# Modulation rows summed in groups, and the second block's head preparation, weight splits and transitions rearranged

### Which function is being tuned?

```python
def rmsnorm_2(x, g):
    xf = x.astype(jnp.float32)
    y = xf * lax.rsqrt(jnp.mean(xf * xf, axis=-1, keepdims=True) + NORM_EPS)
    return (y * g.astype(jnp.float32)).astype(x.dtype)
...
def first_block(x, ...):
    for l in range(DEPTH):
        h = rmsnorm(x, attn_norm[l])
        c_q, c_kv, k_r, q_d, k_d, v_d = jnp.split(h @ w_in[l], split_at, axis=-1)
        o_a = mla_mixer(c_q, c_kv, k_r, ...)
        ...
        o_b = dilated_attention(q_d, k_d, v_d, rel_bias)
        x = x + jnp.concatenate([o_a, o_b], axis=-1) @ w_out[l]
        x = x + conv_ffn(rmsnorm(x, ffn_norm[l]), w_up[l], conv_w[l], conv_b[l], w_down[l])
...
def second_block(x, c, ctx, c_ctx, w_mod, b_mod, ...):
    for i in range(DEPTH):
        last = i == DEPTH - 1
        mod_x = (jax.nn.silu(c) @ w_mod[i] + b_mod[i])[:, None, :]
        mod_c = (jax.nn.silu(c_ctx) @ w_mod[i] + b_mod[i])[None, None, :]
        sh1, sc1, ga1, sh2, sc2, ga2 = jnp.split(mod_x, 6, axis=-1)
        ...
        hx = rmsnorm_2(x, g_pre_mix[i]) * (1.0 + sc1) + sh1
        hc = rmsnorm_2(ctx, g_pre_mix[i]) * (1.0 + csc1) + csh1
        px = hx @ w_in[i]
        pc = hc @ (w_in[i][:, K0:F0] if last else w_in[i])
        kc = rmsnorm_2(pc_kv[..., :KV_W].reshape(B, C, N_KV_HEADS, HEAD_DIM), g_k[i])
        q = rope2d(rmsnorm_2(px[..., Q0:K0].reshape(B, L, N_Q_HEADS, HEAD_DIM), g_q[i]), ang_r, ang_c)
        k = rope2d(rmsnorm_2(px[..., K0:V0].reshape(B, L, N_KV_HEADS, HEAD_DIM), g_k[i]), ang_r, ang_c)
        attn_x = blocked_attention(q, concat([kc, k]), concat([vc, v]))
        four_x = fourier_mix(px[..., F0:H0], w_fourier[i])
        hy_x = hyena_mix(px[..., H0:], ...)
        x = x + ga1 * rmsnorm_2(concat([attn_x, four_x, hy_x]) @ w_out[i], g_post_mix[i])
        if not last:
            ...
        fx = rmsnorm_2(x, g_pre_ffn[i]) * (1.0 + sc2) + sh2
        x = x + ga2 * rmsnorm_2(conv_ffn_2(fx, w_up[i], ...), g_post_ffn[i])
        ...
    return x
```

### Which lines change?

The rows of several chunks are gathered in one `mrow`: each chunk's products place their rows at lines of their own, by a shifted window of `csil`, the first chunk of a group is copied, later ones are added, and the four products with a wider `fold` (24 columns) run once for each group, of which there are 7 (`TURNED`). Chunks 9 and 11 of the second layer's modulation go from the transitions into pairs of the first layer's attention. In the second block the heads' squares are taken tile by tile behind the projections; the last layer's heads take one root and one inverse where there were two, and both row tiles are rotated by the same six operations. The output weights' low parts are made within the attention's pairs. In the transitions a weight's split changes its place among the norms, and the last layer has other counts of `keep_clock`. Besides (not shown) `ones` moves to a place that is reused, `rot` is larger, one split follows the first block's attention on ScalarE, and split counts and one load ahead of the second block move by a piece or two.

```diff
-        MOD2 = [{"start": [0], "heads": [1], "pairs": {0: 2, 2: 3, 4: 4, 6: 5, 8: 6, 10: 7}, "ffn": [8, 9], "end": [10, 11]},
+        MOD2 = [{"start": [0], "heads": [1], "pairs": {0: 2, 1: 3, 3: 4, 4: 5, 6: 6, 7: 7, 9: 9, 10: 11}, "ffn": [8], "end": [10]},
                 {"start": [], "heads": [], "pairs": {}, "ffn": [], "end": []}]
+
+        TURNED = [[(0, 1, 2, 3), (4,), (5, 6, 7, 8, 9, 10), (11,)], [(0, 1, 2, 3, 4, 5, 6, 7, 9, 11), (8,), (10,)]]
+        LAST = {(l, g[-1]): (g[0], g[-1] + 1) for l in range(L) for g in TURNED[l]}
+        FIRST = {(l, g[0]) for l in range(L) for g in TURNED[l]}
+        BEHIND = {(l, c): b for l in range(L) for g in TURNED[l] for b, c in zip(g, g[1:])}
+
+        S_ROWS = {(0, 5), (1, 0)}
...
-                        ins = mm(b[32 * k:32 * k + 32, :], csil[:, 4 * h + k, :], w[:, k, :], h == 0, h == 1)
+                        o = 22 + 32 * (4 * h + k) - 2 * c
+                        ins = mm(b[32 * k:32 * k + 32, :], csil[:, o:o + 32], w[:, k, :], h == 0, h == 1)
...
             def modulation_col(l, c, kind="V"):
+                if (l, c) not in LAST:
+                    return
                 pe.wait_ge(FREE[kind], at(kind + "_free", "modrow", l, c))
                 b = open_("V", "modcol", l, c)
                 for k in range(4):
-                    ins = mm(b[:, 2 * k:2 * k + 2], mrow[:, k * P:(k + 1) * P], fold[:, :])
+                    ins = mm(b[:, 24 * k:24 * k + 24], mrow[:, k * P:(k + 1) * P], fold[:, :])
...
-                keep_clock("V", 12 if last else 0)
+                keep_clock("V", 4 if last else 0)
...
-                to_features2(ph + ("ffn",), range(nt), MOD2[l]["ffn"], (0, 5) if last else (0, 6, 0, 2))
+                to_features2(ph + ("ffn",), range(nt), MOD2[l]["ffn"], (2, 1) if last else (0, 6, 0, 2))
...
                 normalise2(nph, nt - 2, xn4[:, nt - 2, :])
-                splits_to(first, 0)
+                if nt == 4:
+                    splits_to(first, 0)
                 normalise2(nph, nt - 1, xn4[:, nt - 1, :])
+                if nt == 2:
+                    splits_to(first, 0)
...
-                    if p in early[1]:
+                    if p < n and p in early[1]:
                         splits_to(early[0], p - early[1][0])
...
+                    if p >= n and p in early[1]:
+                        splits_to(early[0], p - early[1][0])
...
             def modulation_row(l, c):
                 v.wait_ge(V_full, at("V_full", "modrow", l, c))
-                v.tensor_copy(mrow[:, :], bank("V", "modrow", l, c)).then_inc(V_free, told("V_free", "modrow", l, c))
+                b = bank("V", "modrow", l, c)
+                if (l, c) in FIRST:
+                    v.tensor_copy(mrow[:, :], b).then_inc(V_free, told("V_free", "modrow", l, c))
+                    return
+                kind = "S" if (l, BEHIND[l, c]) in S_ROWS else "V"
+                v.wait_ge(FREE[kind], at(kind + "_free", "modrow", l, BEHIND[l, c]))
+                v.tensor_tensor(mrow[:, :], mrow[:, :], b, ALU.add).then_inc(V_free, told("V_free", "modrow", l, c))
             def modulation_col(l, c):
+                if (l, c) not in LAST:
+                    return
+                a, z = LAST[l, c]
                 v.wait_ge(V_full, at("V_full", "modcol", l, c))
-                m = COL["b_mod_2"] + 48 * l + 4 * c
-                v.tensor_tensor(modc[:, l, :, 4 * c:4 * c + 4], bank("V", "modcol", l, c)[:, 0:8].rearrange("p (m v) -> p v m", v=2),
-                                colp[:, m:m + 4].unsqueeze(1).to_broadcast([P, 2, 4]), ALU.add).then_inc(V_free, told("V_free", "modcol", l, c))
+                m = COL["b_mod_2"] + 48 * l
+                v.tensor_tensor(modc[:, l, :, 4 * a:4 * z].rearrange("p v (c k) -> p v c k", k=4),
+                                bank("V", "modcol", l, c)[:, 0:96].rearrange("p (k c v) -> p v c k", k=4, v=2)[:, :, a:z, :],
+                                colp[:, m + 4 * a:m + 4 * z].rearrange("p (c k) -> p c k", k=4).unsqueeze(1).to_broadcast([P, 2, z - a, 4]),
+                                ALU.add).then_inc(V_free, told("V_free", "modcol", l, c))
...
-                hyena_low(0)
                 if not last:
+                    hyena_low(0)
                     hyena_gate(1)
-                v.wait_ge(head_squares, at("head_squares", ph))
-                parts = [(0, nt, 0, 10)] + ([(2, 4, 8, 10)] if last else [])
-                heads_of = lambda a, t0, t1, h0, h1_: a[:, 0:40].rearrange("p (t h) -> p t h", t=4)[:, t0:t1, h0:h1_]
-                for t0, t1, h0, h1_ in parts:
-                    v.tensor_reduce(heads_of(hx, t0, t1, h0, h1_), sqb[:, t0:t1, h0:h1_, :], AX_X, ALU.add).then_inc(head_sums, told("head_sums", ph, t0))
-                if not last:
-                    hyena_low(1)
-                for t0, t1, h0, h1_ in parts:
-                    n, nh = t1 - t0, h1_ - h0
-                    h_ = heads_of(hr, t0, t1, h0, h1_)
-                    v.wait_ge(head_roots, at("head_roots", ph))
-                    inverse(h_, heads_of(hx, t0, t1, h0, h1_), heads_of(hroot, t0, t1, h0, h1_))
-                    x = bqk[:, t0:t1, h0:h1_, :]
-                    v.tensor_tensor(x, x, h_.unsqueeze(3).to_broadcast([P, n, nh, HD]), ALU.mult).then_inc(vector_step, step())
-                    v.wait_ge(vector_step, steps[0])
-                    for j, hs in ((0, (0, 8)), (1, (8, 10))):
-                        if hs[0] >= h0:
-                            x = bqk[:, t0:t1, hs[0]:hs[1], :]
-                            v.wait_ge(gains_in, at("gains_in", l))
-                            v.tensor_tensor(x, x, gq2[:, j, :].unsqueeze(1).unsqueeze(1).to_broadcast([P, n, hs[1] - hs[0], HD]), ALU.mult).then_inc(vector_step, step())
-                    v.wait_ge(vector_step, steps[0])
-                for t in range(NT):
-                    x = bqk[:, t, :, :].rearrange("p h (a m r) -> p h a m r", a=2, m=2)
-                    c, s = (cs2[:, i, t, :].rearrange("p (a r) -> p a r", a=2).unsqueeze(1).to_broadcast([P, 10, 2, 16]) for i in range(2))
-                    tmp = [rot[:, 320 * i:320 * i + 320].rearrange("p (h a r) -> p h a r", h=10, a=2) for i in range(4)]
-                    if t:
-                        v.wait_ge(vector_step, steps[0])
-                    ins = rotate(x[:, :, :, 0, :], x[:, :, :, 1, :], (c, s, c, s), tmp)
-                    if t == 0:
-                        ins.then_inc(vector_step, step())
+                for t in range(4):
+                    h0 = 0 if t < nt else 8
+                    v.wait_ge(head_squares, at("head_squares", ph, t))
+                    v.tensor_reduce(hx[:, 10 * t + h0:10 * t + 10], sqb[:, t, h0:10, :], AX_X, ALU.add).then_inc(head_sums, told("head_sums", ph, t))
+                hyena_low(0 if last else 1)
+                v.wait_ge(head_roots, at("head_roots", ph))
+                inverse(hr[:, 0:40], hx[:, 0:40], hroot[:, 0:40])
+                h_ = hr[:, 0:40].rearrange("p (t h) -> p t h", t=4)
+                for t0, t1, h0 in ((0, nt, 0), (2, 4, 8)):
+                    if h0 and not last:
+                        continue
+                    x = bqk[:, t0:t1, h0:10, :]
+                    v.tensor_tensor(x, x, h_[:, t0:t1, h0:10].unsqueeze(3).to_broadcast([P, t1 - t0, 10 - h0, HD]), ALU.mult).then_inc(vector_step, step())
+                v.wait_ge(vector_step, steps[0])
+                v.wait_ge(gains_in, at("gains_in", l))
+                for j, t1, h0, h1_ in ((0, nt, 0, 8), (1, 4, 8, 10)):
+                    x = bqk[:, 0:t1, h0:h1_, :]
+                    v.tensor_tensor(x, x, gq2[:, j, :].unsqueeze(1).unsqueeze(1).to_broadcast([P, t1, h1_ - h0, HD]), ALU.mult).then_inc(vector_step, step())
+                v.wait_ge(vector_step, steps[0])
+                x = bqk[:, 0:NT, :, :].rearrange("p t h (a m r) -> p t h a m r", a=2, m=2)
+                c, s = (cs2[:, i, :, :].rearrange("p t (a r) -> p t a r", a=2).unsqueeze(2).to_broadcast([P, NT, 10, 2, 16]) for i in range(2))
+                tmp = [rot[:, 640 * i:640 * i + 640].rearrange("p (t h a r) -> p t h a r", t=NT, h=10, a=2) for i in range(4)]
+                ins = rotate(x[:, :, :, :, 0, :], x[:, :, :, :, 1, :], (c, s, c, s), tmp)
                 ins.then_inc(gqa_heads, told("gqa_heads", ph))
...
-                splits_to(first_piece[ph, "out", 0])
...
-                attention(ph, units2[l], 1, MOD2[l]["pairs"])
+                attention(ph, units2[l], 1, MOD2[l]["pairs"], early=(first_piece[ph, "out", 0], (2, 3, 4) if last else (0, 1)))
...
-                    if i:
-                        ac.wait_ge(V_full, at("V_full", "modcol", 1, cs[i - 1]))
                     copy(mrow[:, :], bank("S", "modrow", 1, cs[i])).then_inc(S_free, mark("S_free", "modrow", 1, cs[i]))
                 for t in range(nt):
                     for h in range(1 if what == "out" else 0, 2):
+                        if (t, h) == (nt - 1, 1):
+                            splits_to(first, 0)
```

(79 more changed lines are left out.)

### What does the profiler show before the change?

The page is one execution under the profiler, slowest core; times in us unless marked ns, Lnnn a source line. Parts: engine busy times, 40 slices in busy tenths (PEclk is TensorE's granted clock), DMA queues, the critical chain, the costliest instruction groups (busy, mean ns, idle before and its releaser), DMA issues.

```text
span 1712.5 us, 22853 instructions
## 1 busy us (share of the span) xinstructions
PE 1643.1 (96%) x8638; PEld 1315.0 (77%) x8638; DVE 1106.4 (65%) x1820; ACT 835.2 (49%) x1524; POOL 263.8 (15%) x321
## 2 busy tenths in 40 slices
PE   8998999999999999999899999999999998999998
PEld 7767888887677888778657788888788695678886
DVE  5685899456858997555475654444433676669974
ACT  5555667455556665341254433333311543556753
POOL 2000111800002115300000001111362000001153
PEclk9999999999999999999999999999999998999999
DMA  8555766564569555442175543333232543146652
GB/s 269 162 185 174 213 191 185 185 200 162 185 209 271 162 164 184 161 143 81 50 262 157 150 122 99 99 98 99 78 120 98 148 130 99 50 118 191 193 178 96
DMA packets 267342, 262.00 MB, mean 153 GB/s; under 512 B 8965, under 2 KB 208937, under 8 KB 266594
## 3 DMA queue, kind: packets, MB, share of 16 engines
q1 hardware_dynamic: 262994, 246.15, 47.1%
q0 software_dynamic: 3952, 14.08, 2.4%
q10 hardware_dynamic: 288, 0.33, 0.1%
HBM read 259.39 MB, written 1.13 MB: 152 GB/s over the span
## 4 chain that ended last, share of the span: by engine, by line
PE 81%; DVE 9%; ACT 3%; DMA 2%; issue 2%; SPq 1%; POOL 1%; DVEq 0%; ACTq 0%; POOLq 0%
PE psv L566 60%; PE pss L566 18%; PE pss L616 2%; DVE wL L1259 2%; DMA ring<-in_w_up 1%; ACT scr L2065 1%; SPq L1036 1%; PE psv L616 1%; DVE scr L1448 1%; SPq L1055 1%; POOL hHL L1086 1%; DVE scr L1447 1%; ACT scr L1914 0%; DMA W<-mix_scratch 0%; ACT wH L1914 0%
## 5 line engine op out<-in xcount | busy, mean ns | idle before, releaser
L566 PE MATMUL psv<-hHL,wH 128*128 128x512 f32 (+1 forms) x1952 | 639.9, 390 | 2.8 <-DVE wL L1259 2.8
L1259 DVE TENSOR_TENSOR wL<-ring,wH 128x1024 fp32r<-128x1024 f32 (+2 forms) x364 | 449.6, 1239 | 252.7 <-ACT wH L1914 249.3
L1914 ACT ACTIVATE wH<-ring 128x1024 fp32r<-128x1024 f32 (+2 forms) x364 | 376.8, 1040 | 298.1 <-PE psv L566 281.5
L566 PE MATMUL psv<-hHL,wL 128*128 128x256 f32 (+1 forms) x1504 | 465.2, 309 | 0.0
L566 PEld LDWEIGHTS psv<-hHL,wH 128*128 128x128 f32 x1952 | 363.7, 188 | 86.7 <-DVE wL L1259 6.3
L566 PE MATMUL psv<-wH,hHL 128*128 128x512 f32 (+2 forms) x936 | 320.6, 391 | 17.2 <-DVE hHL L1266 6.6
L566 PEld LDWEIGHTS psv<-hHL,wL 128*128 128x128 f32 x1504 | 283.8, 189 | 15.9
L566 PE MATMUL pss<-wH,hHL 128*128 128x512 f32 (+3 forms) x808 | 273.0, 383 | 0.0
L566 PEld LDWEIGHTS psv<-wH,hHL 128*128 128x128 f32 x936 | 176.9, 190 | 61.2 <-DVE wL L1259 12.8
L566 PE MATMUL psv<-wL,hHL 128*128 128x512 f32 (+2 forms) x468 | 180.7, 386 | 0.0
L1074 POOL TENSOR_TENSOR W<-scr 128x256 f32<-128x256 f32 (+1 forms) x88 | 82.7, 940 | 595.4 <-ACT scr L2124 595.4
(11 more groups left out here) (266 smaller groups left out, 1692.2 us busy)
## 6 DMA issues: line engine op xcount, KB each, us to landing
ring<-in_w_up SPq DMA_DIRECT2D x176, 512.0 KB, 5.2
ring<-in_w_mod SPq DMA_DIRECT2D x96, 512.0 KB, 4.8
ring<-in_w_down SPq DMA_DIRECT2D x88, 512.0 KB, 4.4
ring<-in_w_in SPq DMA_DIRECT2D x52, 512.0 KB, 4.6
ring<-in_w_out SPq DMA_DIRECT2D x32, 512.0 KB, 4.7
ring<-in_w_in SPq DMA_DIRECT2D x8, 384.0 KB, 5.5
W<-gate_scratch POOLq DMA_DIRECT2D x3, 1024.0 KB, 5.1
ring<-in_w_in SPq DMA_DIRECT2D x8, 288.0 KB, 6.9
```

Of the source, the lines that this page charges most:

```text
L566: return pe.matmul(o, a, b, start=start, stop=stop, skip_group_check=True)
L1259: v.tensor_tensor(lo, raw, hi.bitcast(F32), ALU.subtract).then_inc(piece_split, told("piece_split", p))
L1914: return ac.activation(o, i, ACT.Copy)
```

### How long did it take before?

| | us |
|---|---|
| Median of 3 runs | 1710.84 (1708.39 to 1711.19) |
| The profiled execution, and its span | 1714.32, 1712.5 |
| TensorE (PE) busy | 1643.1 (96%) |
| VectorE (DVE) busy | 1106.4 (65%) |
| ScalarE (ACT) busy | 835.2 (49%) |
| Share of the chain that ended last: PE, DVE, ACT | 81%, 9%, 3% |
| 1420 to 1440 us (last layer's heads): PE, DVE busy, granted clock | 16.07, 12.42, 0.91 |
| 1440 to 1460 us (start of the last attention) | 15.48, 15.20, 0.74 |
| 1460 to 1480 us (the last attention) | 17.14, 15.04, 1.00 |
| 1500 to 1520 us (last transition before an up projection) | 17.71, 14.41, 0.84 |

### What happened to the run time?

The kernel now needs 2.7% less time.

The changed kernel takes 1667.18 us (median of 4 runs, 1664.29 to 1669.88) against 1711.01 us (1708.39 to 1711.82), 43.8 us less: a ratio of 0.9734, 95% interval 0.9715 to 0.9753. The prediction had the direction; its 1689 us missed by 22 us and its range, 1679 to 1702, does not hold the time.

A forecast was written before the change was run, and what follows sets the result against it. TensorE, busy for 96% of the span, was taken to bound the kernel. Terms 5 + 3 + 7 - 2 + 6 + 3 = 22 us gave 1689 us as likeliest, range 1679 to 1702 us.

The forecast's parts named there:

- the column sets: Modulation: 7 sets remain of 24; 17 sets are about 16 us of TensorE, many in waiting attention, so 7 us count.
- the transitions: Both transitions of the first layer: the second row's copy, a 2.49 us wait, and one set go; 3 us each, 6 us.
- the clock: Start of the attention and last up projection: fewer keep-busy products leave the granted clock low; a danger, no gain counted.
- the heads: Heads before block two's attention: about 5 us saved in the last layer, 3 us in the first, from earlier scores.
- Two rows moved into the attention's pairs: First layer's attention: two rows moved into its pairs give back about 2 us.
- the 2.5 that were set aside: Last layer's attention: splits return inside it, VectorE three quarters busy, so of 7.5 us won about 5 us stay.
- The last transition: Last layer's transition: one keep-busy product left before real work and the weight split behind the second normalisation, 3 us.
- The strongest way to a slower kernel: Low clock from fewer keep-busy products, and splits lengthening every early pair: 25 us lost, 1714 us; chance of slower 0.04.
- both places that the prediction named: Start of the attention and of the last up projection, where fewer keep-busy products might leave the granted clock low.

### Why was the prediction right in direction and too small?

**The main cause.** TensorE sets the end, and the change shortened its stream at several places at once. The 17 column sets that no longer run (a set is the eight instructions that turn a row of modulation into columns) are worth 13.7 us: with all 24 sets put back into the changed kernel it took 1680.9 us instead of 1667.2. The second row and what hung on it in two transitions are worth 9.5 us net (put back, with the weight split's old place: 1676.7 us), and the new place of a weight split at the end of block one's attention 8.9 us (put back: 1676.1 us). Each of the three differences is uncertain by some 6 us, by the intervals; undone one at a time they add up to 32 of the 43.8 us. Across all the places, the granted clock makes an estimated 15 us: it was at half speed for 65 us of the span before and 20 us after. The rest, among it 2.8 us in the last transition and 4.4 us at a wait in block one's second down projection, was not tried alone.

The steps of the prediction that failed are terms of its sum: the column sets and the transitions were sized too small, two weight splits in block one and the clock were given no term, and the heads, for which 8 us were forecast, show no net gain.

- **The clock.** The prediction used it only as a danger, that fewer keep-busy products would leave it low. It went the other way, 0.981 to 0.994. Keep-busy products laid into eight waits of the old kernel, with no wait or work taken away, cut the time at half speed from 65 to 34 us and the kernel from 1713.2 to 1703.1 us. Every wait that goes can thus give more than its own length: at the 3.42 us wait behind block one's first attention, which ended at 139.65 us, the clock stood at 0.50 from 137.9 to 144.7 us. No term held that. The Trainium skill, page "TensorE: Matmul & The Clock Gate", section "HAM oscillation — how this bites in real kernels", prices slow time at half its length; by it the change's 45 us would be worth 22 us, an estimate. The run with the keep-busy products gave 10 us for 31 us, a third, and the old kernel's own runs differ by 0.4 us for each us at half speed, so the measurement decides for 15 to 18 us.
- **Column sets, forecast as 7 us of about 16.** The step that failed is that many would hide in attention that waits on other engines. They cost 13.7 us by the medians and 10.5 us in the stages of the profiled run. In a pair a set stands directly between two other products and takes 0.9 us: that TensorE waits somewhere else in the pair makes no room for it.
- **Transitions of the first layer, forecast as 3 us each, 6 in all.** They measured 8.2 and 7.2 us. The wait for the second copy (2.4 us) and one set were right; the row itself (1.7 us, moved away) and the clock in the set and the keep-busy products behind the wait (5.04 us before, 2.84 after) were left out.
- **Two rows moved into the attention's pairs, forecast as a loss of 2 us.** That attention became 7.5 us longer (57.4 to 64.9 us), though it lost five column sets. Two rows of 1.9 us are in it; the larger part is a wait of 4.18 us for the second half of a chunk, and the slow clock behind it. VectorE's split of the output weights is what frees a ring buffer, and the change moved it behind the first pairs, so that the chunk's transfer began late. With only those splits back in their old place the attention took 58.1 us, and with only the rows back in the transitions 58.9 us: the wait needs both, the late split and a chunk in the second pair.
- **Heads, forecast as 5 us in the last layer and 3 in the first.** The stages gained more, 7.5 and 6.5 us up to the scores, and the last attention took the three splits for 0.4 us, not the 2.5 that were set aside. But with the whole old preparation put back the kernel took 1667.2 us, no more than without. It gave back the 7.5 us of the last layer and 2.1 us of the first layer's 6.5, and the first layer's attention got 6.8 us shorter, as the late chunk was gone. By the stages some 4 us should be left; the medians, uncertain by some 6 us, show none.
- **Left out altogether: the split at the end of block one's attention.** The diff has it, the prediction does not. VectorE made a weight's low part while TensorE waited for the last pair's outputs. The wait of 3.42 us became 0.98 us and that of 1.45 us went; undone, 8.9 us came back, 5.4 us of them in the two output projections of the profiled run. Left out too is the split in block one's second down projection: its wait of 2.40 us went, and 4.4 us with it.
- **The last transition, forecast as 3 us.** It measured 2.8 us, with the clock at 0.52 from 1471.5 to 1474.9 us; in the later runs, where the clock did not fall there, the same stage was 4.4 us shorter than before. That the number came so close is in part luck.

The strongest way to a slower kernel was a clock left low and longer early pairs. The clock does stand low at both places that the prediction named, but for less time than before: 3.4 us at the start of the last attention (10.2 before) and 3.4 us in the last transition (6.8 before). Longer early pairs show in the first layer's attention, where the late chunk set them off.

### What carries over to other kernels?

In a kernel whose matmul engine is busy from end to end, count small products at most of their full price, and give each removed wait the slow clock behind it as well as its own length; filling waits with products whose results nobody reads measures that price before anything is rewritten. When an operation frees a buffer that a transfer waits for, moving it behind other work delays the transfer: look for what the freed buffer was to receive, and where that is needed next.

### What did the runs show of the hardware?

- The clock did not fall behind every like wait: behind 1.45 us it fell in the old kernel's second layer (a pair of products took 1.05 us in place of 0.62), and in the changed kernel with that wait put back it did not.
- Time at half speed did not cost half its length here: where keep-busy products took 31 us of it away, the kernel got 10.1 us shorter, and among 13 runs of one unchanged kernel each us at half speed went with about 0.4 us.
- A long stretch of up and down projections took 193.8 us in some profiles and 191.5 us in others, with the same waits named (1.1, 0.4 and 0.2 us) and the granted clock at 1.00; the difference is spread over its products, not in one wait. Why is open; it limits what a single profile's span can tell to about 2 us for each such stretch.
